# Layer 0's first four modulation slots regrouped by feature tiles, the first v slot multiplied by quarters between them

### What is the reference?

```python
silu_c = jax.nn.silu(c)                                   # 1 prompt row, 8 sample rows
mod = silu_c @ p["w_mod"][l] + p["b_mod"][l]              # D=1024 -> 6*D columns
sh1, sc1, gt1, sh2, sc2, gt2 = jnp.split(mod[:, None, :], 6, axis=-1)
h = rmsnorm(x, p["norm1_g"][l]) * (1.0 + sc1) + sh1
mix, r_new, v_rows = token_mixing(h, pos, r0, p, l)       # h @ w_in: u, v, q, k, ...
x = x + gt1 * mix
h = rmsnorm(x, p["norm2_g"][l]) * (1.0 + sc2) + sh2
x = x + gt2 * hier_moe(h, p, l)
```

### What does the change do?

Each of layer 0's first four ring slots now holds the shift and the scale columns of the same two feature tiles. The host's stream is as it was, so each of these slots is loaded by two DMAs, one from a shift slot and one from a scale slot; each takes, of every k, a run of 2 x 128 floats. The v slot is then multiplied by two feature tiles at a time, between the four modulation slots. The load of layer 1's bias moves from the head of the queue to behind the constants; the counts that the waits on `head_loaded`, `rest_loaded`, `slot_loaded` and `samples_ready` look for follow.

```diff
 def layer_steps(l):
-    early = (
-        [("mod", (0, 0)), ("mod", (0, 2)), ("fold", "first"), ("scale", "low"), ("affine", "low")]
-        + [("va", "p0"), ("mod", (0, 1)), ("va", "p1"), ("mod", (0, 3)), ("va", "s"), ("fold", "start"), ("scale", "high"), ("affine", "high")]
-    ) if l == 0 else [("affine", 1)]
+    early = []
+    for g in range(4):
+        early += [("mod", (0, g))] + ([("va", g - 1)] if g else []) + [("fold", f"g{g}"), ("scale", f"g{g}"), ("affine", f"g{g}")]
+    early = early if l == 0 else [("affine", 1)]
...
+            def load_quarter(n):
+                l, (_, (_, g)) = LOADS[n]
+                for part_n in range(2):
+                    held = cut(ring[n % RING][:, :], KT, 2, 2 * P)[:, :, part_n, :]
+                    at = row_of((l, ("mod", (l, 2 * part_n + g // 2))))
+                    sp.dma_start(held, row(stream, at).rearrange("p (k q w) -> p k q w", k=KT, q=2)[:, :, g % 2, :]).then_inc(slot_loaded[n % RING], 16)
...
-            sp.dma_start(bias_next[:, :], params[1, :, 0:6 * KT]).then_inc(head_loaded, 16)
             sp.dma_start(cst[:, 0:CFIRST], consts[:, 0:CFIRST]).then_inc(head_loaded, 16)
             first_v = LOAD_AT[0, ("v", 0)]
-            for n in range(RING):
-                if n == first_v:
-                    load_half(n, 0)
-                else:
-                    load(n)
+            load_quarter(0)
+            load_half(first_v, 0)
+            for n in range(1, RING):
+                if n != first_v:
+                    load_quarter(n)
...
+                    sp.dma_start(bias_next[:, :], params[1, :, 0:6 * KT]).then_inc(rest_loaded, 16)
...
+                elif n == RING:
+                    load_quarter(n)
                 else:
                     load(n)
...
                     elif kind == "va":
-                        first_v(l, i, range(KT // 2))
+                        if i == 2:
+                            wait_rest(l, ("v", 0))
+                        for name in ("p0", "p1"):
+                            first_v(l, name, range(2 * i, 2 * i + 2))
+                        if i == 1:
+                            first_v(l, "s", range(KT // 2))
                     elif step == ("v", 0):
-                        if l == 0:
-                            wait_rest(l, step)
-                        for name in ("p0", "p1", "s"):
-                            first_v(l, name, range(KT // 2 if l == 0 else 0, KT))
+                        for name in ("p0", "p1"):
+                            first_v(l, name, range(KT - 2 if l == 0 else 0, KT))
+                        first_v(l, "s", range(KT // 2 if l == 0 else 0, KT))
...
-                            for k in range(KT):
+                            for k in features_of("g0"):
                                 prompt(k)
...
-                        if i in ("low", "high"):
+                        if i in QUARTERS:
+                            settle()
                             for part_n in (1, 2):
                                 samples(l, i, part_n)
                                 settle()
+                            for k in range(features_of(i).stop, min(features_of(i).stop + 2, KT)):
+                                prompt(k)
```

More of the change, by code:

```diff
@@ L92 @@
 GROUPS_OF_MODS = {
-    (0, "first"): [(0, 0), (0, 2)],
-    (0, "start"): [(0, 1), (0, 3)],
+    (0, "g0"): [(0, 0)],
+    (0, "g1"): [(0, 1)],
+    (0, "g2"): [(0, 2)],
+    (0, "g3"): [(0, 3)],
     (0, "token"): [(0, i) for i in range(4, MODS)],
@@ L102 @@
 YBANK = 7
+QUARTERS = ("g0", "g1", "g2", "g3")
 RIDE = P + NS
@@ L213 @@
             LAST_TILE[_l, _s] = (_l, _s, "modp")
-        elif _s == ("va", "p0"):
+        elif _s == ("va", 0):
             LOADS.append((_l, ("v", 0)))
@@ L230 @@
 HALVED = [key[1][0] == "pair" or key == (0, ("v", 0)) for key in LOADS]
+QUARTERED = [key[0] == 0 and key[1] in [("mod", (0, g)) for g in range(4)] for key in LOADS]
+LOAD_TURN = [sum(1 + QUARTERED[m] for m in range(n % RING, n + 1, RING)) for n in range(len(LOADS))]
 REST_TURN = [sum(HALVED[n % RING:n + 1:RING]) for n in range(len(LOADS))]
@@ L632, in features_of, with scale_at, shift_at, norm_made @@
         def features_of(n):
-            return {"low": range(KT // 2), "high": range(KT // 2, KT)}.get(n, range(KT))
+            return range(2 * int(n[1]), 2 * int(n[1]) + 2) if n in QUARTERS else range(KT)
+        def scale_at(n):
+            return 4 * int(n[1]) + 2 if n in QUARTERS else 4 * KT if n == 2 else KT
+        def shift_at(n):
+            return 4 * int(n[1]) if n in QUARTERS else 3 * KT if n == 2 else 0
+        def norm_made(m, n):
+            return int(n[1]) + 1 if n in QUARTERS else m + len(QUARTERS)
         def row(ap, index):
@@ L699, in _ @@
             pool.memset(novf[:, :], 0.0).then_inc(setup_done, 1)
-            pool.wait_ge(rest_loaded, 32)
+            pool.wait_ge(rest_loaded, 48)
             def inverse_root(l, n):
@@ L801, in slot @@
                 n = LOAD_AT[l, key]
-                pe.wait_ge(slot_loaded[n % RING], 16 * (n // RING + 1))
+                pe.wait_ge(slot_loaded[n % RING], 16 * LOAD_TURN[n])
                 return ring[n % RING]
@@ L835, in first_v @@
                 if name == "s":
-                    pe.wait_ge(samples_ready, m + 1 if ks == range(KT // 2) else m + 2)
+                    pe.wait_ge(samples_ready, ks.stop // 2 if l == 0 else norm_made(m, 1))
                 for k in ks:
@@ L952, in _ @@
                             pe.wait_ge(silu_c_ready, 1)
-                            pe.wait_ge(head_loaded, 48)
+                            pe.wait_ge(head_loaded, 32)
                         mod_product(l, step)
@@ L977, in _ @@
                         if l == 0 and step == ("u", 0):
-                            pe.wait_ge(rest_loaded, 32)
+                            pe.wait_ge(rest_loaded, 48)
                         feature_seven(l, step, hT, sums_h, 1)
@@ L1102, in _ @@
                         out = wait_free(pe, (l, step, "lg"))
-                        pe.wait_ge(samples_ready, m + 2)
+                        pe.wait_ge(samples_ready, norm_made(m, 2))
                         for k in range(KT):
@@ L1328, in _ @@
             apply(cT[:, :, :], cT[:, :, :], ACT.Silu).then_inc(silu_c_ready, 1)
-            act.wait_ge(head_loaded, 48)
+            act.wait_ge(head_loaded, 32)
             load_sqrt()
@@ L1344, in _ @@
                         m = norm_of(l, 2 if i == 2 else 1)
-                        act.wait_ge(scale_ready, m + 1 if i == "low" else m + 2)
-                        shift = 3 * KT if i == 2 else 0
-                        for k in features_of(i):
+                        act.wait_ge(scale_ready, norm_made(m, i))
+                        ks = features_of(i)
+                        for k in ks:
                             act.wait_ge(scaled_ready, m * KT + k + 1)
                             apply(hT[:, k, 0:SEQ], hT[:, k, 0:SEQ], ACT.Identity, scale=scaled[:, k, 0:1],
-                                  bias=mod_of(l)[:, shift + k, 0:1]).then_inc(affine_ready, 1)
+                                  bias=mod_of(l)[:, shift_at(i) + k - ks.start, 0:1]).then_inc(affine_ready, 1)
                     elif step == ("v", 1):
@@ L1363, in _ @@
                         if l == 0 and i == 0:
-                            act.wait_ge(rest_loaded, 32)
+                            act.wait_ge(rest_loaded, 48)
                         first_partial(l, step)
@@ L1557, in take_mod @@
                 l, i = key[1][1]
-                bias = (R("bmod") if l == 0 else bias_next)[:, 4 * i:4 * i + 4].rearrange("p (f o) -> p f o", o=1).broadcast_to([P, 4, ROWS])
+                bias = R("bmod") if l == 0 else bias_next
+                if l == 0 and i < 4:
+                    each = bias[:, 0:2 * KT].rearrange("p (a k o) -> p a k o", a=2, o=1)[:, :, 2 * i:2 * i + 2, :].broadcast_to([P, 2, 2, ROWS])
+                else:
+                    each = bias[:, 4 * i:4 * i + 4].rearrange("p (a k o) -> p a k o", a=2, o=1).broadcast_to([P, 2, 2, ROWS])
                 dst = mod_of(l)[:, 4 * i:4 * i + 4, :]
+                pairs = dst.rearrange("p (a k) r -> p a k r", a=2)
                 parts = wait_made(dve, key)[:, :].rearrange("p (c j r) -> p c r j", c=4, j=4)[:, :, 0:ROWS, :]
@@ L1562, in take_mod @@
                 settle()
-                dve.tensor_tensor(dst, dst, bias, ALU.add)
+                dve.tensor_tensor(pairs, pairs, each, ALU.add)
                 settle()
@@ L1568, in scale @@
                 ks = features_of(n)
-                at, gain = (4 * KT, "g2") if n == 2 else (KT, "g1")
+                at, gain = scale_at(n), "g2" if n == 2 else "g1"
                 gains = R(gain)[:, ks.start:ks.stop].rearrange("p (k o) -> p k o", o=1).broadcast_to([P, len(ks), ROWS])
-                dve.scalar_tensor_tensor(scaled[:, ks.start:ks.stop, :], mod_of(l)[:, at + ks.start:at + ks.stop, :], 1.0, gains, ALU.add, ALU.mult).then_inc(scale_ready, 1)
```

(11 more changed lines are left out.)

### Where does the old version spend its time?

The page is one execution under the profiler, slowest core; times in us unless marked ns, Lnnn a source line. Parts: engine busy times, 40 slices in busy tenths (PEclk is TensorE's granted clock), DMA queues, the critical chain, the costliest instruction groups (busy, mean ns, idle before and its releaser), DMA issues.

```text
span 1605.9 us, 24827 instructions
## 1 busy us (share of the span) xinstructions
PE 1565.6 (97%) x9958; PEld 1080.8 (67%) x9958; DVE 869.9 (54%) x1812; ACT 275.5 (17%) x566; POOL 57.2 (4%) x103
## 2 busy tenths in 40 slices
PE   6999999999999999999999999999999998999997
PEld 3899888765698544444459999886649965444443
DVE  2676764565753454334457768556475434434436
ACT  3210000112200431111131100011121033111111
POOL 0000000001001100000000000000010001000000
PEclk9999999999999999999999999999999999999999
DMA  9734575488943799999983446535896438999993
GB/s 397 299 133 158 218 281 235 158 346 336 416 147 132 284 393 421 421 421 421 423 344 139 155 156 265 207 114 238 329 395 252 158 119 332 422 421 421 422 421 143
DMA packets 49810, 461.41 MB, mean 287 GB/s; under 512 B 5968, under 2 KB 6224, under 8 KB 10144
## 3 DMA queue, kind: packets, MB, share of 16 engines
q1 hardware_dynamic: 44656, 414.38, 64.5%
q10 hardware_dynamic: 3456, 37.75, 5.6%
q0 software_dynamic: 1584, 7.69, 1.2%
HBM read 415.88 MB, written 43.91 MB: 286 GB/s over the span
## 4 chain that ended last, share of the span: by engine, by line
PE 86%; issue 7%; DMA 3%; DVE 2%; ACT 1%; POOL 1%; DVEq 0%; SPq 0%; POOLq 0%; ACTq 0%
PE ps L795 86%; DMA state_sample_out<-ring 1%; DMA ring<-stream 1%; ACT work L1255 1%; DMA ovd<-sorted_rows 0%; DVE rope L1577 0%; DMA sorted_rows<-work,packed_rows 0%; DVEq L1521 0%; DMA cst<-consts 0%; POOL sorted_rows L761 0%; POOL kzm L741 0%; POOL rstd L709 0%; DVE hT L2129 0%; DVE hT L1595 0%; ACT L1255 0%
## 5 line engine op out<-in xcount | busy, mean ns | idle before, releaser
L795 PE MATMUL ps<-ring,work 128*64 128x512 f32 x1536 | 339.3, 595 | 2.8 <-ACT work L1255 2.8
L795 PEld LDWEIGHTS ps<-ring,work 128*64 128x64 f32 x1536 | 113.3, 137 | 211.2 <-issue 209.4
L795 PE MATMUL ps<-work,ring 128*128 128x160 f32 (+2 forms) x1600 | 231.4, 307 | 0.0
L1255 ACT ACTIVATE work<-ps 128x256 f32<-128x256 f32 (+5 forms) x238 | 102.3, 444 | 741.8 <-PE ps L795 733.2
L795 PEld LDWEIGHTS ps<-work,ring 128*128 128x128 f32 x1600 | 217.4, 191 | 13.4
L795 PE MATMUL ps<-ring,hT 128*32 128x128 f32 (+2 forms) x1776 | 171.4, 313 | 5.0 <-ACT hT L1255 5.0
L795 PE MATMUL ps<-hT,ring 128*128 128x160 f32 (+2 forms) x1024 | 169.7, 320 | 0.8 <-DMA ring<-stream 0.8
L795 PEld LDWEIGHTS ps<-hT,ring 128*128 128x128 f32 x1024 | 149.3, 191 | 17.7 <-issue 2.9
L795 PEld LDWEIGHTS ps<-ring,hT 128*32 128x32 f32 (+1 forms) x1776 | 126.8, 132 | 42.9 <-issue 29.3
L795 PE MATMUL ps<-work 128*128 128x288 f32 (+3 forms) x608 | 152.1, 393 | 3.4 <-DVE hT L2103 2.6
L795 PEld LDWEIGHTS ps<-work 128*128 128x128 f32 (+1 forms) x608 | 100.7, 185 | 53.9 <-issue 26.9
(11 more groups left out here) (222 smaller groups left out, 1169.6 us busy)
## 6 DMA issues: line engine op xcount, KB each, us to landing
ring<-stream SPq DMA_DIRECT2D x194, 1024.0 KB, 10.8
ring<-stream SPq DMA_DIRECT2D x95, 2048.0 KB, 8.9
state_sample_out<-ring ACTq DMA_DIRECT2D x16, 2048.0 KB, 9.1
state_out<-prm ACTq DMA_DIRECT2D x8, 512.0 KB
work<-sorted_rows SPq DMA_DIRECT2D x6, 512.0 KB, 5.1
prm<-params SPq DMA_DIRECT2D x1, 2608.5 KB, 27.7
prm<-params POOLq DMA_DIRECT2D x1, 2608.5 KB, 16.6
cst<-consts SPq DMA_DIRECT2D x1, 1651.0 KB, 21.0
```

What stands on the lines that cost most here:

```text
L795: return nc.tensor.matmul(out, lhsT, rhs, start=start, stop=stop, **k)
L1255: return act.activation(out, in_, func, **k)
```

### How fast was the old version?

| | before |
|---|---|
| median of 3 runs, us | 1609.2 (1608.85 to 1611.48) |
| span of the profiled execution, us | 1605.9 |
| TensorE matmuls busy | 1565.6 us, 97% |
| VectorE / ScalarE busy | 54% / 17% |
| HBM traffic over the span | 286 GB/s |
| chain of work that ended last | TensorE 86%, issue 7%, DMA 3% |
| mean granted TensorE clock | 0.995 of full speed |

### What happened to the run time?

The kernel needs nearly the same time, 0.24% more.

The changed kernel takes 1612.05 us (median of 20 runs, 1609.71 to 1613.56), the kernel before, run beside it, 1607.99 us: 4.06 us more. The ratio is 1.0024, with a 95% interval of 1.0017 to 1.003: slower. The profiled execution spans 1610.9 us (its own time 1612.51).

What follows compares the result with a forecast made beforehand. TensorE bounds the kernel through the first v slot, fed by DMA at its limit; landing at 21.9 us plus 25.8 us of queue nearly matches the earlier 47.7 us, a fallen clock adds up to 1.9: 1610.0 us, range 1605.5 to 1618.0.

Steps and rivals of the forecast that it cites:

- the wait for the first activations: TensorE's 2.65 us gap before the first activations in layer 0; claimed to become a wait for the second regrouped slot.
- The rate: Stream of regrouped slots in 1 KB runs: estimated at 350 GB/s when steady, so two slots take 2.4 us longer.
- The rival that the stream runs at 205 GB/s: Strongest way to slower: each regrouped slot takes 10 us, v slot ends near 63 us, time about 1624 us; no own chance.
- the load of c: The only load before with 1 KB runs: 74 GB/s at share 0.36, some 205 GB/s at full share, first latencies included.
- 25.8 us to the end of the v slot: TensorE's queue after the landing: modulation products 5.8 us, v rounds 14.0, transposes 2.1, samples 2.2, one gap 1.7.
- a shift at this place is carried on unchanged: Later parts of layer 0 take over a shift of this size unchanged, since TensorE is 86% of the chain.
- the landing of the second regrouped slot: Claimed at 19.5 us at 441 GB/s, 21.9 us at the estimated 350 GB/s; break-even 21.9, or 20.0 with fallen clock.
- The clock: TensorE's clock may again fall behind the wait for the second regrouped slot, adding up to 1.9 us: 27.7 instead of 25.8.

### Why the direction was right and the loss larger than predicted

**The main cause.** The change made the kernel 4.06 us slower (1612.05 against 1607.99 us) because the regrouped modulation slots (2 MB of weights each) come from HBM in contiguous runs of 1 KB. The stream then moves 348 GB/s where it moved 441, with the DMA engines just as busy (share 1.10 against 1.04); TensorE is ready for the second slot 18.3 us into the kernel, and it is there only at 23.5 us. With the regrouped slots loaded in whole 16 KB rows and nothing else undone, the kernel took 1608.36 us, not to be told from before; with the kernel before loading its old slots in 1 KB runs and nothing else done, it took 1610.62 us against 1607.77. In both runs the short runs go with two DMAs per slot instead of one, and these were not tried apart; but the first half of the v slot (the weights of the layer's first v product), also a DMA of 1 MB but in runs of 8 KB, came through the changed kernel's own stream at about 400 GB/s (13 to 15 us), which speaks for the runs. The Trainium skill's "DMA: Bandwidth & Descriptors" (Specifications) gives 512 bytes and more as the size from which a transfer runs at line rate; these traces do not agree, since 1 KB runs stay at 348 GB/s beside 441. The same page of the Trainium skill, under "Why small descriptors are slow (HBM only)", counts about 3 cycles of overhead per packet on trn2; by its formula a 1 KB packet would take 35 cycles instead of 32, an estimate of 403 GB/s from 441. The measured fall, 93 GB/s, is over twice what this overhead alone would make.

**The second cause.** The half v slot was queued ahead of the second modulation slot. With the 1 KB runs kept but this half queued behind, the second product started at 20.13 instead of 23.53 us, and the v slot ended 3.07 us earlier; the time, 1609.82 us against 1608.07 before, is not clearly apart from that of the change. With whole rows it is, if narrowly: with this half queued behind as well, the kernel took 1605.69 us, 2.38 us less than the kernel before (ratio 0.9985, 0.9976 to 0.9994), where with the half ahead it was no faster (1.0006, 0.9997 to 1.0016).

**What the prediction had right.** It forecast 1610.0 us, in a range of 1605.5 to 1618.0, and 1612.05 lies in it. But the forecast was 0.8 us above the 1609.2 us it started from, and the loss is five times that: a change within 0.2% had the largest chance (0.45), and what came is 0.24% slower, to which it gave 0.30. The mechanism was named: the wait for the first activations becomes a wait for the second regrouped slot, whose landing decides, and 1 KB runs slow the stream. The rate was estimated at 350 GB/s and is 348. That it is so close is luck: no row of the kernel before shows such a rate, and the estimate lies between 205 GB/s, read from the load of c at the start of the kernel, and 441 with no working given. The rival that the stream runs at 205 GB/s did not come. From that landing the prediction counted 25.8 us to the end of the v slot, or 27.7 with the clock fallen; measured are 51.36 - 23.53 = 27.8 us, and 49.36 - 23.42 = 25.9 us with the wait filled by matmuls and the clock held. That a shift at this place is carried on unchanged holds to 391 us (3.56 us in the trace).

**The step that failed** is the landing of the second regrouped slot: 21.9 us predicted, 23.53 measured. Its sum was 17.1 us of before, plus 2.4 for the half v slot, plus 2.4 for the slower runs, each priced as if the other were not there. Taken singly, the half costs what was predicted and the runs somewhat more: with whole rows the second product starts at 19.42 us (2.3 us later than before), and with the 1 KB runs but the half behind at 20.13 us (3.0 us later). Together they cost 6.4 us and not 4.8: 4.11 us for the runs where the half is ahead, 3.40 us for the half in a stream of runs. A part of what was missed is the start of the stream, for which the prediction used the steady rate too. In the two stretches from 6 to 9 us it moved only 237 and 297 GB/s; beside 348 that is (111 + 51) x 1.5 = 0.24 MB, or 0.7 us. Even the first slot now made TensorE wait 1.14 us. The other 0.9 us was not traced to a cause.

**The clock** was carried as a possible 1.9 us, and it fell. Behind 5.24 us without work TensorE was granted 0.50 of its clock (1.2 of 2.4 GHz), and one modulation product and eight v products took 2.4 us more than at 1.00 (3.64 and 4.40 against 1.92 and 3.70). The kernel before had lost 1.67 us in the same way, so of the 3.56 us of loss at the end of the v slot the clock makes about 0.75. With that wait filled by matmuls that nobody reads, the clock held and the v slot ended 2.00 us earlier, while the second slot landed no sooner. The time did not show it (1611.13 us, ratio 1.0023 beside 1.0024 for the change), so its share of the final 4.06 us is not shown.

**What stays open.** The times follow the end of the first v slot only within about 2 us. With whole rows it comes 1.61 us earlier and the time is no lower; with whole rows and the half v slot queued behind, it comes 3.59 us earlier and the time falls by 2.38 us. Part of the difference arises between 387 and 416 us, where the chain of waits runs through the stores of the sample states and the slot loads behind them: there the changed kernel's lag grows from 3.56 to 4.29 us, and the lead of the kernel with whole rows and the half behind shrinks from 3.59 to 2.84 us. From there to the end the profiled executions of the kernel before, the changed one and four of the five experiments all take 1190.3 to 1191.3 us (the one with the filled wait 1195.6), so their traces show no later place where the kernels part. The rest was not traced to a cause, and single executions of the kernel before differ by more (1604.4 to 1613.96 us).

### What carries over to other kernels?

Before regrouping what a load brings, look at the contiguous run that is left: the same bytes in 1 KB runs cost a quarter more of the stream's time here, and laying the weights out on the host in the order of use avoids it. When an early step needs less data, put just that data at the head of the queue; 1 MB that is needed later, queued ahead of it, held up the next step by 2.3 us in a stream of whole rows and 3.4 us in one of 1 KB runs. A wait at a slot's landing is to be priced with the clock behind it, and a stream's rate at its start apart from its steady rate.

### What did the runs show of the hardware?

- Runs of 1 KB cost 47 ns per KB and engine (16 engines at 348 GB/s) where whole rows cost 37 ns (441 GB/s): some 10 ns per run, with the DMA share at 1.10 against 1.04, so nothing in the share tells of the loss.
- SyncE itself was held: the issue of the half v slot behind the two DMAs of the first regrouped slot took 4.26 us, and those two together 1.53 us. Before, the issue of such a half took 0.43 us (`4.46 0.43 SPq L649 DMA_DIRECT2D ring<-stream  x1`). Whether this held the stream back between 6 and 9 us was not tried.
- Taking layer 1's bias out of the head of the queue brought nothing in the changed kernel: ScalarE's first use of the constants started at 7.39 us instead of 7.34. With the slots in whole rows it started at 6.99 and 7.20 us (half v slot ahead and behind).
